# A four-layer diffusion backbone on eight cores: other stages between the scan's steps, modulation one layer ahead, x loaded whole, half of y transposed early

### Which function is being tuned?

```python
u = rmsnorm(x, g_norm1) * (1 + sc1) + sh1
proj = u @ w_in                      # xp, su, sv, q, k, v, o_pre, gate_pre, br_pre
y_a = pool_branch(xp, w_pool, pool_scale, grid)
y_b = su * (w_sgu @ rmsnorm(sv) + b_sgu)       # in chunks of 128 tokens
y_c = sigmoid(o_pre) * rmsnorm_per_head(h_f + flip(h_b))   # two mLSTM scans
merged = sum_r sigmoid(br_pre[r]) * (y_r @ w_branch[r])
x = x + gt1 * (merged @ w_out)
u2 = rmsnorm(x, g_norm2) * (1 + sc2) + sh2
x = x + gt2 * (square(relu(u2 @ w_ff1)) @ w_ff2)
```

### What does the change do?

- In the scan's steps, `su` takes the place of `xp` (which goes ahead of the scan); `sgu`, `o` and the `ada` blocks leave it, and ten pairs stand in it instead of seven. `o` and `sgu` follow the scan, interleaved with four pairs.
- Modulation: layer 0 computes blocks 0 to 3 in the head, between the transposes of x, and 4 to 11 among its pairs. Layers 1 to 3 get all twelve blocks in the feed-forward of the layer ahead.
- The head: x is loaded into eight buffers at once, ahead of most constants; the memset of `vw_ext` is gone.
- The tail: eight buffers; the first half of y is transposed ahead of the last feed-forward tile and stored without waiting for a buffer.

```diff
         for k in range(4):
-            FILL[k][0].append(("xp", 2 * k))
-            FILL[k][1].append(("xp", 2 * k + 1))
+            FILL[k][0].append(("su", 2 * k))
+            FILL[k][1].append(("su", 2 * k + 1))
             FILL[4 + k][0].append(("d", 2 * k))
             FILL[4 + k][1].append(("d", 2 * k + 1))
-            FILL[10 + k][0] += [("o", 2 * k), ("o", 2 * k + 1)]
         for t in range(NT):
-            FILL[t][1].append(("sgu", t))
             FILL[8][t // 4].append(("ya", t))
-        for i in range(7):
-            FILL[9 + i][1].append(("pair", i))
-        for s, k in ((3, 1), (8, 2), (15, 3)):
-            FILL[s][1].append(("ada", k))
-        PAIRS = range(7, 48)
...
-        ADA_PAIR = {11: 4, 19: 5}
-        ADA_FF1 = {2: 6, 3: 7, 4: 8, 5: 9, 6: 10, 7: 11}
+        n = 0
+        for s in range(9, 16):
+            for k in ((0, 1) if s % 2 == 0 else (1,)):
+                FILL[s][k].append(("pair", n))
+                n += 1
+
+        BEHIND = []
+        for k in range(4):
+            BEHIND += [("pair", n + k), ("o", 2 * k), ("sgu", 2 * k), ("o", 2 * k + 1), ("sgu", 2 * k + 1)]
+        BEHIND += [("pair", i) for i in range(n + 4, 48)]
+
+        HSQ = {n + k: (2 * k, 2 * k + 1) for k in range(4)}
+        HRS = n + 4
+        HN = {16: 0, 17: 1, 19: 2, 21: 3, 23: 4, 25: 5, 27: 6, 28: 7}
...
+        ADA_PAIR = [{11 + 4 * k: (0, 4 + k) for k in range(8)}] + [{} for _ in range(depth - 1)]
+        ADA_FF1 = [{i: (l + 1, k) for k, i in enumerate((11, 19, 27, 35, 43, 51, 59, 63))} if l + 1 < depth else {} for l in range(depth)]
+        ADA_FF2 = [{8 + k: (l + 1, 8 + k) for k in range(4)} if l + 1 < depth else {} for l in range(depth)]
...
+            q.wait_ge(ident_ld.pre(0))
+            for i in range(16):
+                t, cg = i // 2, i % 2
+                q.wait_ge(x_ld[t].pre(0))
+                ps = tile(("x", i), ev_head(i))
+                for c4 in range(4):
+                    c = cg * 4 + c4
+                    m = mm(ps[:, c4 * 128:(c4 + 1) * 128], x_tm[t][:, c * 128:(c + 1) * 128], ident[:])
+                m.then_inc(p_x.sem, 1)
+                if i % 4 == 3:
+                    q.wait_ge(a_sc.pre(0))
+                    ada(0, i // 4)
...
-                proj_fm(l, "su", ("su", l), p_su, range(8))
-                ada(l, 0)
-
+                proj_tm(l, "xp", ("xp", l), p_xp, None, range(8))
...
             for i in range(8, 16):
                 if i == 13:
                     assign(("ms", l + 1, 0, 0))
+                if i == 15 and l == depth - 1:
+                    for k in range(8):
+                        assign(("y", k))
...
-            q.wait_ge(consts.pre(9))
-            v_.tensor_copy(out=ident_bf[:], in_=ident[:])
-            v_.tensor_scalar(out=keepS[:], in0=keep[:], scalar1=1.0 / SHIFT, scalar2=None, op0=ALU.mult)
-            v_.memset(vw_ext[:], 0.0).then_inc(d_init.sem, 1)
...
+            s_.dma_start(out=ident[:], in_=ident_in).then_inc(ident_ld.sem, 16)
+            s_.dma_start(out=cond_sb[:], in_=cond_in).then_inc(cond_ld.sem, 16)
             for t in range(NT):
-                if t > 1:
-                    q.wait_ge(p_x.pre((t - 2) * 2 + 1))
-                s_.dma_start(out=io_tm[t % 2], in_=x_in[tok(t), :]).then_inc(x_ld[t % 2].sem, 16)
+                s_.dma_start(out=x_tm[t], in_=x_in[tok(t), :]).then_inc(x_ld[t].sem, 16)
```

More of the change, by code:

```diff
@@ L230, in build_program @@
         merged = arena[:, 5 * 4096:7 * 4096].rearrange("p (c t) -> p c t", c=8)
-        io_tm = [arena[:, 0:4096].bitcast(F32)[:, i * 1024:(i + 1) * 1024] for i in range(2)]
+        x_tm = [arena[:, i * 2048:(i + 1) * 2048].bitcast(F32) for i in range(NT)]
+        u_flat = u_fm[:].rearrange("p c t -> p (c t)")
+        y_tm = [u_flat[:, i * 2048:(i + 1) * 2048].bitcast(F32) for i in range(4)] + x_tm[0:4]
         hff_lo = arena[:, 0:4 * 4096].rearrange("p (c t) -> p c t", c=16)
@@ L272, in build_program @@
         D_EV = [("kf", 0), ("kf", 2), ("q", 0), ("q", 2), ("v", 0), ("v", 2), ("kf", 4), ("kf", 6), ("q", 4), ("q", 6), ("kt", 0),
-                ("kt", 2), ("v", 4), ("v", 6), ("kt", 4), ("kt", 6)] + [(st, i) for st in ("su", "xp", "yc") for i in range(0, 8, 2)]
+                ("kt", 2), ("v", 4), ("v", 6), ("kt", 4), ("kt", 6)] + [(st, i) for st in ("xp", "su", "yc") for i in range(0, 8, 2)]
         A_EV = [("kf", 1), ("kf", 3), ("q", 1), ("q", 3), ("v", 1), ("v", 3), ("kf", 5), ("kf", 7), ("q", 5), ("q", 7), ("kt", 1),
                 ("kt", 3), ("v", 5), ("v", 7), ("kt", 5), ("kt", 7)]
-        A_EV += [(st, i) for st, step in (("su", 2), ("xp", 2), ("d", 1), ("ya", 1), ("yc", 2)) for i in range(step - 1, 8, step)]
+        A_EV += [(st, i) for st, step in (("xp", 2), ("su", 2), ("d", 1), ("ya", 1), ("yc", 2)) for i in range(step - 1, 8, step)]
         consts = sig("consts", step=16)
-        x_ld = [sig(f"x_ld{i}", step=16) for i in range(2)]
+        ident_ld, cond_ld = sig("ident_ld", step=16), sig("cond_ld", step=16)
+        x_ld = [sig(f"x_ld{i}", step=16) for i in range(NT)]
         w_ld = [sig(f"w_ld{i}", step=16) for i in range(NSLOT + 2)]
@@ L286, in build_program @@
         m_st = sig("m_st", per=1, step=16)
-        y_st = [sig(f"y_st{i}", step=16) for i in range(2)]
+        y_st = sig("y_st", step=16)
         p_x = sig("p_x")
-        p_ada = sig("p_ada", per=12, head=4)
+        p_ada = sig("p_ada")
         p_sq = sig("p_sq", per=4)
@@ L303, in build_program @@
         d_ev = sig("d_ev", per=len(D_EV), head=8)
-        d_mod = sig("d_mod", per=12, head=4)
+        d_mod = sig("d_mod")
         d_AB = sig("d_AB", per=2, head=1)
@@ L337, in build_program @@
         a_o = sig("a_o", per=8)
-        a_hs = sig("a_hs", per=36)
+        a_hs = sig("a_hs", per=34)
         a_sg = sig("a_sg", per=48)
@@ L346, in ev @@
             return d_ev.at(l, D_EV.index((stage, i))) if (stage, i) in D_EV else a_ev.at(l, A_EV.index((stage, i)))
+        YT = [(t, cg) for t in range(4) for cg in range(2)] + [(t, cg) for cg in range(2) for t in range(4, 8)]
         def ev_tail(i):
@@ L432, in assign_unit, with assign_ada @@
                 assign((st, l, i), *([(block, l)] if block else []), low=low)
+        def assign_ada(l, ng):
+            ADA_N[l, ng] = len(ADA_N)
+            assign(("ada", l, ng), ("ada", l, ng))
         for i in range(16):
             assign(("x", i))
-        for ng in range(4):
-            assign(("ada0", ng), ("ada", 0, ng))
+            if i % 4 == 3:
+                assign_ada(0, i // 4)
         for l in range(depth):
@@ L469, in build_program @@
                     assign_unit(l, st, i, low=True)
[L470 to L474, removed]
+            for st, i in BEHIND:
+                assign_unit(l, st, i)
+                if st == "pair" and i in ADA_PAIR[l]:
+                    assign_ada(*ADA_PAIR[l][i])
+                if st == "pair" and i in YCT:
                     assign_unit(l, "yc", YCT[i])
@@ L484, in build_program @@
                 assign(("ff1", l, i), ("ff1", l, b))
-                if i % 8 == 7 and b in ADA_FF1:
-                    assign_unit(l, "ada", ADA_FF1[b])
+                if i in ADA_FF1[l]:
+                    assign_ada(*ADA_FF1[l][i])
             for i in range(8):
@@ L493, in build_program @@
                     assign(("ms", l + 1, 0, 0))
+                if i == 15 and l == depth - 1:
+                    for k in range(8):
+                        assign(("y", k))
                 assign(("ff2", l, i), *(("ff2", l, kg, 1) for kg in range(4)))
+                if i in ADA_FF2[l]:
+                    assign_ada(*ADA_FF2[l][i])
         assign(("ms", depth, 0, 1))
-        for i in range(16):
+        for i in range(8, 16):
             assign(("y", i))
@@ L521, in block_of @@
                 ng = rest[0]
-                at = p_ada.pre(ng) if l == 0 and ng < 4 else p_ada.at(l, ng - 4) if ng >= 4 else p_ada.at(l - 1, 8 + ng)
-                return rows(w_ada[l, :, ng * 512:(ng + 1) * 512]), KC, 512, at
+                return rows(w_ada[l, :, ng * 512:(ng + 1) * 512]), KC, 512, p_ada.pre(ADA_N[l, ng])
             if name == "pool":
@@ L616, in proj_tm, with ada @@
                     m.then_inc(done.sem, 1)
-            def ada(l, k):
-                if k < len(ada_units(l)):
-                    ada_mm(("ada", *ada_units(l)[k]), tile(("ada", l, k), d_mod.at(l, k))[:, 0:4], p_ada)
+            def ada(l, ng):
+                ada_mm(("ada", l, ng), tile(("ada", l, ng), d_mod.pre(ADA_N[l, ng]))[:, 0:4], p_ada)
             def k_by_tokens(l, tiles):
@@ L704, in fill, with y_tile @@
                     pair(l, i)
-                elif st == "ada":
-                    ada(l, i)
-            q.wait_ge(consts.pre(9))
-            q.wait_ge(d_init.pre(0))
[L710 to L720, removed]
+            def y_tile(i):
+                t, cg = YT[i]
+                ps = tile(("y", i), ev_tail(i))
+                q.wait_ge(d_fin.pre((t // 4) * 8 + cg * 4 + 3))
```

(133 more changed lines are left out.)

71 lines of the change are left out of this document (29 added, 42 removed).

### Where does the old version spend its time?

How to read it: one execution, slowest core, us unless ns; L and a number is a source line. 1 busy time by engine, 2 the same in 40 slices (tenths; PEclk the granted TensorE clock), 3 DMA queues, 4 the chain that set the end, 5 groups by cost and what they waited for, 6 DMA issues and landing times.

```text
span 2347.8 us, 35211 instructions; the slowest of 8 cores (2333.5 to 2347.8 us)
## 1 busy us (share of the span) xinstructions
PE 2163.8 (92%) x12452; PEld 1058.9 (45%) x12452; DVE 1012.4 (43%) x2037; ACT 772.4 (33%) x1527; POOL 179.4 (8%) x220
## 2 busy tenths in 40 slices
PE   3895999999998799999999699999999979999998
PEld 3453444444454344444445344444445534434444
DVE  2385565321248465421137657432124846542113
ACT  0533523430243352532033343343023335253202
POOL 1000000011001010011100100001100001001000
PEclk9897999999999799999999799999999979999999
DMA  8658575599165694489625867459825468447531
GB/s 161 96 105 160 98 119 74 78 147 131 27 90 135 102 144 76 72 124 146 95 37 112 157 103 120 62 76 148 131 40 90 116 116 136 72 72 116 82 54 72
DMA packets 209834, 240.36 MB, mean 102 GB/s; under 512 B 12544, under 2 KB 189696, under 8 KB 209664
## 3 DMA queue, kind: packets, MB, share of 16 engines
q0 software_dynamic: 194944, 210.25, 58.7%
q1 hardware_dynamic: 14720, 27.85, 3.8%
HBM read 419.56 MB, written 12.65 MB: 184 GB/s over the span
## 4 chain that ended last, share of the span: by engine, by line
PE 83%; DMA 7%; DVE 5%; issue 3%; ACT 2%; DVEq 0%; SPq 0%; ACTq 0%; POOLq 0%
PE psum L580 83%; DMA s_wslot<-w_in 5%; DVE s_C L1089 1%; DVE s_ftile L1092 1%; DMA s_arena<-x 1%; ACT s_u_fm L867 1%; DVE s_arena L1096 0%; DMA y<-s_arena 0%; DMA s_gfin<-gfin 0%; DVE s_x_fm L1092 0%; ACT s_Cd_bf L867 0%; ACT L867 0%; DVE s_vw_ext L1145 0%; ACT s_Cout L867 0%; DVE s_C L1092 0%
## 5 line engine op out<-in xcount | busy, mean ns | idle before, releaser
L580 PE MATMUL psum<-s_u_fm,s_wslot 128*128 128x512 bf16 x4352 | 994.8, 384 | 48.6 <-ACT s_u_fm L867 25.5
L580 PEld LDWEIGHTS psum<-s_u_fm,s_wslot 128*128 128x128 bf16 x4352 | 424.2, 99 | 554.7 <-issue 72.2
L580 PE MATMUL psum<-s_arena,s_wslot 128*128 128x512 bf16 x2304 | 539.7, 381 | 20.8 <-DMA s_wslot<-w_branch 12.4
L580 PEld LDWEIGHTS psum<-s_arena,s_wslot 128*128 128x128 bf16 x2304 | 225.3, 98 | 297.4 <-issue 30.6
L1092 DVE SCALAR_TENSOR_TENSOR s_x_fm<-psum,s_modfm,s_x_fm 128x512 f32<-128x512 f32 x128 | 96.1, 751 | 414.6 <-PE psum L580 414.5
L580 PE MATMUL psum<-s_wslot,s_u_fm 128*128 128x512 bf16 x1024 | 244.1, 389 | 18.5 <-DMA s_wslot<-w_in 18.4
L867 ACT ACTIVATE s_tmpb<-psum 128x512 bf16<-128x512 f32 x256 | 152.2, 596 | 278.3 <-PE psum L580 276.2
L867 ACT ACTIVATE s_ftile<-psum 128x512 f32<-128x512 f32 x224 | 134.0, 598 | 320.8 <-PE psum L580 316.5
L867 ACT ACTIVATE s_arena<-psum 128x512 bf16<-128x512 f32 (+1 forms) x152 | 89.3, 596 | 269.3 <-PE psum L580 254.6
L867 ACT ACTIVATE s_ftile<-s_x_fm 128x512 bf16<-128x512 f32 x108 | 64.5, 623 | 314.8 <-DVE s_x_fm L1092 314.8
L580 PEld LDWEIGHTS psum<-s_wslot,s_u_fm 128*128 128x128 bf16 x1024 | 98.9, 100 | 127.2 <-issue 31.2
(11 more groups left out here) (128 smaller groups left out, 1760.6 us busy)
## 6 DMA issues: line engine op xcount, KB each, us to landing
s_wslot<-w_ff POOLq DMA_DIRECT2D x56, 1024.0 KB, 10.7
s_wslot<-w_in POOLq DMA_DIRECT2D x52, 1024.0 KB, 12.3
s_wslot<-w_ada POOLq DMA_DIRECT2D x48, 1024.0 KB, 11.9
s_wslot<-w_branch POOLq DMA_DIRECT2D x12, 1024.0 KB, 10.8
s_wslot<-poolm POOLq DMA_DIRECT2D x12, 832.0 KB, 5.9
s_cin<-cinit SPq DMA_DIRECT2D x32, 258.0 KB, 6.8
c_out<-s_Cout SPq DMA_DIRECT2D x32, 258.0 KB, 5.3
s_wslot<-w_out POOLq DMA_DIRECT2D x8, 1024.0 KB, 11.4
```

Of the source, the lines that this page charges most:

```text
L580: return t_.matmul(out, lhsT=lhsT, rhs=rhs, start=start, stop=stop)
```

### How long did it take before?

| | before |
|---|---|
| time, median of 3 | 2347.53 us (2347.1 to 2348.85) |
| profiled execution: time / span of the slowest core | 2349.74 / 2347.8 us |
| TensorE matmul busy | 2163.8 us (92%) |
| VectorE / ScalarE busy | 1012.4 / 772.4 us |
| software queue (weights) | 210.25 MB, 58.7% of 16 engines' span |
| TensorE idle for a weight of `w_in` | 41.5 us in 8 waits |

### Did it help?

Change in run time: -0.93%.

The changed kernel took 2325.7 us (median) against 2347.1 us before: 0.9907 of the time, 95% interval 0.9894 to 0.9919, about 22 us less. The forecast was 2267 us, 80 us less.

The account below looks back on a forecast made before the run. TensorE was taken to bound the kernel nearly everywhere except the head, each layer's scan and the tail. Sum: 2347.5 - 64 (scan) - 18 (head) - 9 (tail) + 10 (layer 0), about 2267 us, range 2235 to 2305.

Parts of the forecast that it names:

- 16 us a layer: Scan of each layer: some 14 us of idle and slow clock go, gating's vector work gives perhaps 2 more; 64 in all.
- the output gate and the gating matmuls are only moved: Scan of each layer: this work is not saved; TensorE pays it behind the scan.
- perhaps 2 us more: Scan of each layer: gain from the gating stage's vector work leaving the early steps, within the 16 us a layer.
- I charge 10 us: Layer 0: loss from computing its own eight adaLN blocks among the pairs, 24 us of transfers against 23 us of matmuls.
- I count 18 us: Head: gain as the memset goes, TensorE having started after 26.8 us; transfers of x and four adaLN blocks still bound it.
- some 9 us: Tail: gain from eight buffers and early first-half transposes, after 7 us of transposes put ahead of the last feed-forward tile.
- The feed-forward: Feed-forward: one adaLN load per weight load was already carried without stalls.

### Why was the prediction wrong, and what the runs showed?

The kernel became faster, as forecast, but by 22 us and not by 80 (2325.7 us, ratio 0.9907; the range began at 2235 and ended at 2305). The main cause of the gain is that layers 1 to 3 find their modulation computed: with those blocks put back into the scan and among the pairs, everything else kept, the kernel took 1.0005 of the time before, and 28.7 of the 30.3 us that these layers had gained were gone. The rest of the forecast was lost at four places: against it layers 1 to 3 are 17.7 us short, layer 0 16.1, the head 13.1 and the tail 11.3.

**The scan, "16 us a layer".** The forecast was that with fewer loads ahead of the gate weight most of TensorE's waits for weights would go. The mechanism is there: summed over the three stretches from one feed-forward to the next, in the mean of the cores, TensorE waited 62.1 us for weights with the modulation loads put back, and 32.8 without. But before the change it was 34.6, so hardly any of this wait went in the changed kernel: its shorter steps bring TensorE to the gate weight sooner, and it has a new wait of its own. The stretches still gained 8.1, 9.9 and 12.3 us, in other waits (50.7 to 35.0) and in busy time (1589.1 to 1576.2, the granted clock rising from 0.965 to 0.980). The step that failed is "the output gate and the gating matmuls are only moved". Once they are moved, the weight of the output gate's projection holds one of the four slots, the one that the second branch weight needs next. That weight is now issued at 836.10 us, two pairs ahead of its use, after 21 us in which the transfer engines were idle (share 0.00), and TensorE waits 7.38 us in layer 1. With the output gate and the gating stage put ahead of the pairs, nothing removed, that wait is gone, the three stretches gain 15.3, 15.5 and 16.6 us over before, and the kernel takes 0.9811 of the time before. That this is close to the forecast 16 is partly luck. Of these 47.4 us the waits for weights gave only 16.8, where the forecast had 30; busy time gave 16.5 and other waits 14.3. It also took the 16 us that TensorE waited in layer 0 for every layer, while in the trace of before the same core waited 14.1, 11.5 and 12.2 us in layers 1 to 3.

That a wait for a weight costs more than itself is in the rows: behind those 7.38 us four matmuls took 1.87 us that otherwise take 1.03, and eight took 2.97 instead of 1.89; in layer 0, from 320 to 340 us, with TensorE half idle, the granted clock was 0.62, so that it ran at 1.2 GHz for much of it and not at 2.4. The Trainium skill's page "TensorE: Matmul & The Clock Gate" (section "HAM oscillation — how this bites in real kernels") says that a wait for a transfer between groups of matmuls can let the next group begin at half rate; this trace agrees, with 1.87 against 1.03 us.

**VectorE's gating work, "perhaps 2 us more".** It left the nine steps ahead of the first pair, and they fell from 50 to 36 us in layer 1. I had priced it low, and it is low: with the gating stage put back into those steps they took 48.9 us, while the stretches between feed-forwards stayed within 2.3 us of the changed kernel's and its time, at 0.9940 of before, is 8 us worse with an interval that begins near zero. The shorter steps mostly wait for weights instead: 32.8 us of such waits against 7.7 with the long steps. A second change in each step, a read-out that no longer waits for the copied state, which I overlooked, is worth nothing measurable: undone, the kernel took 0.9892 of the time before.

**Layer 0, "I charge 10 us".** Here the size was wrong. From its first projection to its feed-forward layer 0 went from 332.3 to 342.4 us, where the forecast had 6 us of gain. Its eight modulation loads fill the transfer engines (share 1.02 to 1.10 in the windows with waits) while gate and branch weights queue behind them. With these eight loads left out, their matmuls kept on another weight, it took 323.8 us: the charge is 18.6 us and not 10, and without it the layer gains 8.5 us.

**The head, "I count 18 us".** It gained 4.9. The step that failed is to count the start behind the memset, at 26.8 us, as lost time: in those 27 us the transfer engines were already full (share 0.97), and the forecast itself named transfers as the bound. Now TensorE waits for the modulation weights instead, 12.19 us for the third block, which runs at 48.59 us, the fourth at 55.78. With the four blocks put behind all transposes of x they ran as late, and the head was only 2.6 us shorter.

**The tail, "some 9 us".** It became 2.3 us longer. The step that failed is that early transposes are a gain. Before, the first half of y was transposed in 7.38 us of TensorE's idle time, straight behind the last mean square, while the final norm was computed; now its 7.31 us stand ahead of the last feed-forward tile, in TensorE's path, and behind it TensorE idles 4.47 us, after which the second half takes 10.28 us instead of 7.38. With the first half put back, and the eight buffers kept, the tail was 249.8 us, 6.3 less than in the changed kernel and 4.0 less than before. Not all of these 4.0 us are the buffers' worth: 2.6 of them lie behind the last mean square, where the copies had waited, and 1.3 ahead of it, where two modulation blocks of the last layer (0.94 us each in the trace of before) have left the feed-forward.

**The feed-forward** was judged rightly: of the twelve modulation blocks that it now computes for the next layer, TensorE waited on the slowest core only for the ninth, 2.10 us in layer 0 and 1.92 us in layer 1.

What each of these gives was measured apart; all of them in one kernel were not.

### What carries over to other kernels?

When a stage that holds a weight is moved, ask which load waits for its slot and how much matmul time stands between its last use and that load's first: here two pairs were too little for a load of 13.85 us, and six were enough in layers 1 to 3. Idle time of the busiest engine is worth only what its next wait leaves of it, so a wait at the start counts little while transfers run beneath it, and work that already fills a wait should not be moved into the path. Loads are best moved to a stage whose matmuls outlast its transfers: eight loads cost 18.6 us among layer 0's pairs, while twelve for the next layer in the feed-forward cost some 2 us of waiting.

### What I had not expected of the hardware

The transfer engines stood idle for 21 us directly ahead of TensorE's longest weight wait in layer 1, because the only load to come waited for its slot: the mean share of the software queue (60.2% over the run) tells nothing about such a place. The clock effect reached into the tail too: 64 passes of float32 transposes took 7.38 us where 0.59 us of idle time stood ahead of them, and 10.28 us behind 4.47 us of it, at a granted clock of 1.00 and 0.71.
